# Slabs-first setup, a down matmul that writes token rows, an increment in place of a drain, and an earlier arrival of SyncE at a barrier

### What is the reference?

```python
def expert_choice_ffn(h, w_router, w_gate, w_up, w_down):
    B, N, D = h.shape
    cap = EC_CAPACITY_FACTOR * N // N_EXPERTS          # 2 * N // 16
    aff = jax.nn.softmax((h @ w_router).astype(jnp.float32), axis=-1)
    gate, idx = lax.top_k(jnp.swapaxes(aff, 1, 2), cap)
    xs = jax.vmap(lambda hb, ib: hb[ib])(h, idx)
    hid = jax.nn.silu(jnp.einsum("becd,edf->becf", xs, w_gate)) * jnp.einsum("becd,edf->becf", xs, w_up)
    ys = jnp.einsum("becf,efd->becd", hid, w_down) * gate[..., None].astype(h.dtype)
    return jax.vmap(lambda yb, ib: jnp.zeros((N, D), yb.dtype).at[ib.reshape(-1)].add(yb.reshape(-1, D)))(ys, idx)

def run_trunk(x, cond, ..., lb_all, p):
    for l in range(DEPTH):                              # 2
        mod = jax.nn.silu(cond) @ p["w_ada"][l] + p["b_ada"][l]
        sh1, sc1, g1, sh2, sc2, g2 = jnp.split(mod[:, None, :], 6, axis=-1)
        h = rms_norm(x, p["norm1_g"][l]) * (1 + sc1) + sh1
        y, (st_hg, st_ssd, st_ret) = mixer_block(h, s0, rope, lb_all[l], l, p)
        x = x + g1 * y
        h = rms_norm(x, p["norm2_g"][l]) * (1 + sc2) + sh2
        x = x + g2 * expert_choice_ffn(h, p["w_router"][l], p["w_gate"][l], p["w_up"][l], p["w_down"][l])
    return rms_norm(x, p["final_g"]), ...
```

### Which lines change?

Four parts. (1) Setup: the slabs are issued ahead of, and between, the constants; layer 0's `lb` is copied on the chip and no longer goes through DRAM; SyncE arrives at the first barrier before the second block of `w_in`, and block G has a semaphore of its own. (2) Experts: the down matmul has the hidden rows as weights and `w_down` as the moving operand, so that its result has tokens on the partitions. The 128 sample rows go in two halves of 512 columns; the 16 prompt rows go as four quarters of 256 columns, to partitions 0, 32, 64 and 96 of one bank. The transposes back and ScalarE's copies are gone; the prompt rows are scattered with four indirect DMAs of 1 KB rows, two ahead of the sample rows' scatter and two behind it. (3) GpSimd, which has waited for the landing of all scatters, increments the count of the sixth barrier in place of a drain. (4) SyncE arrives at the fifth barrier before it issues weights and meets the others behind them.

```diff
@@ SyncE, setup
+            load_early(0, 0)
+            sp.dma_start(cst[:, :], const_f).then_inc(const_in, 16)
+            sp.dma_start(a_mask, const_m).then_inc(const_in, 16)
+            load_early(0, 1)
+            for l in range(DEPTH):
+                sp.dma_start(a_lb[:, l, :], row_bc(hg_lb[l].rearrange("d w -> (d w)"), 512)).then_inc(lb_in, 16)
+            load_early(0, 2)
             load_vectors(0)
-            for i in range(4):
-                load_early(0, i)
+            load_early(0, 3)
+            sp.wait_ge(primed, 1)
             load_x(0, 0, 1)
+            load_w_in(0, "A")
             sp.wait_ge(dve_once, LB_DONE)
             sp.sem_inc(tick, 1)
-            for l in range(DEPTH):
-                sp.dma_start(lb_d[l], a_lbs[:, l].rearrange("p a b -> p (a b)")).then_inc(lb_in, 16)
+            sp.dma_start(lb_d[1], a_lbs[:, 1].rearrange("p a b -> p (a b)")).then_inc(lb_in, 16)
             arrive(sp)
-            load_w_in(0, "ABG")
-            sp.wait_ge(lb_in, 16 * 2 * DEPTH)
-            sp.sem_inc(tick, 1)
+            load_w_in(0, "B")
...
-                sp.dma_start(h_lb.rearrange("p a b -> p (a b)"), lb_d[l]).then_inc(sem["h_lb"], 16)
-                load_slab(l, 0, l * (NT - 1) + 1, 0)
-                load_x(l, 1, l * NT + 2)
+                    sp.wait_ge(lb_in, 48)
+                    sp.sem_inc(tick, 1)
+                    sp.dma_start(h_lb.rearrange("p a b -> p (a b)"), lb_d[l]).then_inc(lb_in, 16)
+                    load_slab(l, 0, l * (NT - 1) + 1, 0)
+                    load_x(l, 1, l * NT + 2)
+                else:
+                    load_x(l, 1, l * NT + 2)
+                    load_w_in(l, "G")
+                    load_slab(l, 0, l * (NT - 1) + 1, 0)
@@ SyncE, experts
+                arrive(sp)
                 if nl < DEPTH:
                     load_vectors(nl)
                     for i in range(4):
...
                 for p in range(2):
                     load_gate_up(l, p, p)
                     load_down(l, p, p)
-                barrier(sp, l, 5)
+                meet(sp, l, 5)
@@ TensorE
-            def down(n, m, p, next_n):
-                pe.wait_ge(sem["e_h"], by("e_h", n))
+            def down(n, m, p):
                 pe.wait_ge(sem[f"e_d{p}"], by(f"e_d{p}", m))
 
-                for ch in range(DC):
+                def token_rows(bk, c0):
                     for f in range(FC):
-                        o = (ch % 3) * (CAP_S + CAP_P)
-                        mm = pe.matmul(bank[:, DOWN_BANK[ch // 3], o:o + CAP_S + CAP_P], e_wd[p][:, f, ch * P:(ch + 1) * P], e_h[:, f, :],
+                        pe.wait_ge(sem["e_h"], by("e_h", n, f + 1))
+                        mm = pe.matmul(bank[:, bk, :], e_h[:, f, 0:CAP_S], e_wd[p][:, f, c0:c0 + 512], start=(f == 0), stop=(f == FC - 1))
+                    mm.then_inc(sem["e_dn"], 1)
+
+                token_rows(3, 0)
+                for f in range(FC):
+                    for g in range(4):
+                        mm = pe.matmul(bank[32 * g:32 * g + CAP_P, 6, 0:Q], e_h[:, f, CAP_S:], e_wd[p][:, f, Q * g:Q * (g + 1)],
                                        start=(f == 0), stop=(f == FC - 1))
-                    if ch % 3 == 2 or ch == DC - 1:
-                        mm.then_inc(sem["e_dn"], 1)
-
-                pe.wait_ge(sem["e_xta"], by("e_xta", next_n))
-                pe.wait_ge(sem["e_xtd"], by("e_xtd", next_n))
-                for ch in range(DC):
-                    if ch % 3 == 0:
-                        pe.wait_ge(sem["e_yt"], by("e_yt", n, ch // 3 + 1))
-                    mm = turn(bank[:, ch // 4, (ch % 4) * P:(ch % 4 + 1) * P], e_yt[:, ch, 0:CAP_S])
-                    if ch % 4 == 3:
-                        mm.then_inc(sem["e_bk"], 1)
-                for ch in range(DC):
-                    mm = turn(bank[0:CAP_P, 2 + ch // 4, (ch % 4) * P:(ch % 4 + 1) * P], e_yt[:, ch, CAP_S:])
-                mm.then_inc(sem["e_bk"], 1)
+                mm.then_inc(sem["e_dn"], 1)
+                token_rows(7, 512)
@@ ScalarE
-            def take_down(n):
...
@@ VectorE
+            step(dve.tensor_copy(h_lb, a_lbs[:, 0]))
...
+                dve.wait_ge(sem["e_dn"], by("e_dn", n, 1))
+                dve.scalar_tensor_tensor(out=e_y[:, 0:512], in0=bank[:, 3, :], scalar=e_g[:, 0:1],
+                                         in1=gate_row[:, 1, 1, 0:512], op0=ALU.mult, op1=ALU.mult).then_inc(sem["e_y"], 1)
+                dve.wait_ge(sem["e_dn"], by("e_dn", n, 2))
+                dve.scalar_tensor_tensor(out=e_yp[:, 0:Q], in0=bank[:, 6, 0:Q], scalar=e_g[:, 1:2],
+                                         in1=e_gq, op0=ALU.mult, op1=ALU.mult).then_inc(sem["e_y"], 1)
+                dve.wait_ge(sem["e_dn"], by("e_dn", n))
+                dve.scalar_tensor_tensor(out=e_y[:, 512:D], in0=bank[:, 7, :], scalar=e_g[:, 0:1],
+                                         in1=gate_row[:, 1, 1, 512:D], op0=ALU.mult, op1=ALU.mult).then_inc(sem["e_y"], 1)
@@ GpSimd
+                    quarters = x_d.rearrange("t (g c) -> (t g) c", g=4)
+                    def quarter(g):
+                        pool.indirect_dma_start(quarters, bass.IndirectOffsetOnAxis(ap=k_jp[0:CAP_P, g:g + 1].bitcast(U32), axis=0),
+                                                e_yp[32 * g:32 * g + CAP_P, 0:Q], None, compute_op=ALU.add)\
+                            .then_inc(sem["e_scp"], 16)
+
+                    quarter(0)
+                    quarter(1)
+                    pool.wait_ge(sem["e_y"], by("e_y", n))
+                    pool.sem_inc(tick, 1)
                     pool.indirect_dma_start(x_d, bass.IndirectOffsetOnAxis(ap=k_j[:, 0:1].bitcast(U32), axis=0), e_y, None, compute_op=ALU.add)\
                         .then_inc(sem["e_sc"], 16)
-                    pool.wait_ge(sem["e_y"], by("e_y", n))
-                    pool.sem_inc(tick, 1)
-                    pool.indirect_dma_start(x_d, bass.IndirectOffsetOnAxis(ap=k_j[0:CAP_P, 1:2].bitcast(U32), axis=0), e_yp[0:CAP_P, :], None, compute_op=ALU.add)\
-                        .then_inc(sem["e_scp"], 16)
+                    quarter(2)
+                    quarter(3)
...
                 pool.wait_ge(sem["e_sc"], by("e_sc", l * NE + NE))
                 pool.wait_ge(sem["e_scp"], by("e_scp", l * NE + NE))
                 pool.sem_inc(tick, 1)
-                barrier(pool, l, 6)
+                pool.sem_inc(phase_end, 1)
+                meet(pool, l, 6)
```

More of the change, by code:

```diff
@@ L321, in trunk @@
         s_diag = [v.rearrange("p (a b) -> p a b", b=P) for v in (r_gy, r_xn, r_junk)] + [r_ht]
-        DOWN_BANK = (3, 6, 7)
+        Q = D // 4
         take = carve(DC * (512 + 512 + 272))
@@ L336, in trunk @@
         e_yp = take(D)
-        e_yt = take(DC, CAP_S + CAP_P)
-        aff_two = [e_yt.rearrange("p a b -> p (a b)")[0:LISTS, 512 * i:512 * (i + 1)] for i in range(2)]
+        e_gq = e_yp[:, Q:2 * Q]
+        aff_rows = take(1024)
+        aff_two = [aff_rows[0:LISTS, 512 * i:512 * (i + 1)] for i in range(2)]
         k_v = take(P)[0:LISTS, :]
@@ L345, in trunk @@
         k_idx = take(2, NE)
+        k_row = take(4, NE)
+        k_jp = take(4)
         k_val = take(2, NE)
@@ L402, in trunk @@
             "h_T": 3, "h_ev1": 3 , "h_qk": 2, "h_tt": 8, "h_x": 14, "h_kc": 7, "h_kb": 2,
-            "h_lv": 8, "h_lc": 8, "h_dS": 2, "h_oe": 2, "h_qe": 1, "h_st": 48, "h_lb": 16,
+            "h_lv": 8, "h_lc": 8, "h_dS": 2, "h_oe": 2, "h_qe": 1, "h_st": 48,
             "z_in": 16, "u_mm": 1, "u_ev": 1, "z_mm": 3, "z_eZ": 1, "z_eK": 1, "z_eV": 1, "z_st": 32,
@@ L415, in trunk @@
             "e_w0": 32, "e_w1": 32, "e_d0": 16, "e_d1": 16, "e_ic": 1, "e_jc": 1, "e_gc": 1, "e_xg": 32, "e_xT": 3, "e_xtd": 2,
-            "e_xta": 1, "e_gu": 4, "e_sg": 4, "e_h": 4, "e_dn": 3, "e_yt": 3, "e_bk": 3, "e_y": 3, "e_sc": 16, "e_scp": 16,
+            "e_xta": 1, "e_gu": 4, "e_sg": 4, "e_h": 4, "e_dn": 3, "e_y": 3, "e_sc": 16, "e_scp": 64,
         }
-        for group in ("A", "BG", "U", "V", "ZK"):
+        for group in ("A", "B", "G", "U", "V", "ZK"):
             for tag in group:
@@ L481, in _ @@
         def _(sp):
-            sp.dma_start(cst[:, :], const_f).then_inc(const_in, 16)
-            sp.dma_start(a_mask, const_m).then_inc(const_in, 16)
             sp.dma_start(cond[:, :, 0], c_ctx.rearrange("(p c) -> p c", c=DC), allow_slow_non_contiguous=True).then_inc(cond_in, 16)
             sp.dma_start(cond[:, :, 1], c[0].rearrange("(p c) -> p c", c=DC), allow_slow_non_contiguous=True).then_inc(cond_in, 16)
-            for l in range(DEPTH):
-                sp.dma_start(a_lb[:, l, :], row_bc(hg_lb[l].rearrange("d w -> (d w)"), 512)).then_inc(lb_in, 16)
-            sp.wait_ge(primed, 1)
             def load_x(l, t, n):
@@ L839, in gate_up @@
                 for f in range(FC):
-                    if f == 0:
-                        pe.wait_ge(sem["e_yt"], before("e_yt", n))
-                    if f == 3:
+                    if f == 2:
```

(43 more changed lines are left out.)

### Where does the old version spend its time?

The page is one execution under the profiler, slowest core; times in us unless marked ns, Lnnn a source line. Parts: engine busy times, 40 slices in busy tenths (PEclk is TensorE's granted clock), DMA queues, the critical chain, the costliest instruction groups (busy, mean ns, idle before and its releaser), DMA issues.

```text
span 2884.3 us, 43390 instructions
## 1 busy us (share of the span) xinstructions
PE 2606.0 (90%) x16540; PEld 1925.8 (67%) x16540; DVE 1294.0 (45%) x2726; ACT 625.6 (22%) x1298; POOL 655.4 (23%) x740
## 2 busy tenths in 40 slices
PE   3999989999899499999969999999999956999994
PEld 1555566665565299999935566566655536999994
DVE  2455545556775612222125554555577743222222
ACT  1233322112211112112123332221121101121121
POOL 0000013444542012122100000444464401112111
PEclk8999999999899599999989999999999977999997
DMA  8433331212543778788643333211144345778774
GB/s 285 155 103 103 110 123 55 82 70 82 200 140 105 279 254 290 262 278 291 206 156 103 105 123 112 89 61 72 63 184 157 113 168 191 275 262 292 277 242 148
DMA packets 223146, 480.63 MB, mean 167 GB/s; under 512 B 26318, under 2 KB 78238, under 8 KB 220574
## 3 DMA queue, kind: packets, MB, share of 16 engines
q1 hardware_dynamic: 205502, 422.12, 41.2%
q0 software_dynamic: 11264, 37.76, 5.1%
q10 hardware_dynamic: 6240, 18.87, 1.8%
HBM read 395.07 MB, written 83.64 MB: 166 GB/s over the span
## 4 chain that ended last, share of the span: by engine, by line
PE 78%; DVE 9%; issue 4%; DMA 3%; SPq 3%; ACT 2%; POOL 1%; POOLq 1%; DVEq 0%; ACTq 0%
PE bank L813 22%; PE bank L846 18%; PE bank L857 9%; PE bank L820 7%; PE bank L784 6%; PE bank L906 6%; DVE work L1522 5%; PE bank L1010 3%; ACT work L1225 2%; PE bank L921 1%; PE bank L1144 1%; SPq L499 1%; PE bank L1061 1%; PE bank L800 1%; DMA work<-x_d 1%
## 5 line engine op out<-in xcount | busy, mean ns | idle before, releaser
L813 PE MATMUL bank<-work 128*128 128x512 f32 (+1 forms) x1728 | 740.5, 576 | 23.1 <-ACT work L1225 12.7
L813 PEld LDWEIGHTS bank<-work 128*128 128x128 f32 x1728 | 319.7, 193 | 341.8 <-issue 304.6
L1225 ACT ACTIVATE work<-bank 128x256 f32<-128x256 f32 (+6 forms) x716 | 285.7, 432 | 1084.2 <-PE bank L846 318.4
L846 PE MATMUL bank<-work 128*128 128x144 f32 x4096 | 511.6, 287 | 2.2 <-DVE work L1522 2.2
L846 PEld LDWEIGHTS bank<-work 128*128 128x128 f32 x4096 | 507.9, 191 | 3.0 <-issue 2.4
L1522 DVE TENSOR_TENSOR work<-work 128x256 f32<-128x256 f32 (+3 forms) x629 | 361.1, 603 | 191.3 <-PE bank L1010 104.2
L784 PE MATMUL bank<-cst,work 128*128 128x128 f32 (+3 forms) x1888 | 253.1, 284 | 139.6 <-DVE work L1982 36.3
L1225 ACT ACTIVATE work<-work 128x256 f32<-128x256 f32 (+3 forms) x247 | 169.1, 685 | 805.1 <-DVE work L1522 495.4
L784 PEld LDWEIGHTS bank<-cst,work 128*128 128x128 f32 (+3 forms) x1888 | 213.0, 144 | 185.1 <-issue 48.5
L1522 DVE TENSOR_TENSOR work<-bank,work 128x144 f32<-128x144 f32 (+2 forms) x218 | 90.1, 420 | 509.2 <-ACT work L1225 501.7
L906 PE MATMUL bank<-work 128*128 128x512 f32 x576 | 264.0, 612 | 5.3 <-ACT work L1225 2.2
(11 more groups left out here) (153 smaller groups left out, 2144.1 us busy)
## 6 DMA issues: line engine op xcount, KB each, us to landing
work<-in_w_gate_dram SPq DMA_DIRECT2D x32, 2048.0 KB, 8.4
work<-in_w_up_dram SPq DMA_DIRECT2D x32, 2048.0 KB, 13.3
work<-in_w_down_dram SPq DMA_DIRECT2D x32, 2048.0 KB, 12.3
work<-in_w_ada_dram SPq DMA_DIRECT2D x32, 1024.0 KB, 5.9
work<-sum_d SPq DMA_DIRECT2D x18, 1024.0 KB, 5.0
work<-in_w_ada_dram SPq DMA_DIRECT2D x8, 2048.0 KB, 12.8
work<-in_w_in_dram SPq DMA_DIRECT2D x8, 2048.0 KB, 15.7
hT_d<-work SPq DMA_DIRECT2D x18, 512.0 KB, 3.6
```

Source lines behind the costliest of these rows:

```text
L813: mm = pe.matmul(bank[:, bk, 0:w.shape[-1]], h[:, ch, :], w[:, ch, :], start=(ch == 0), stop=(ch == DC - 1))
L846: mm = pe.matmul(bank[:, 4 + f, o:o + CAP_S + CAP_P], w[:, ch, f * P:(f + 1) * P], e_xt[:, ch, :], start=(ch == 0), stop=(ch == DC - 1))
L1225: return act.activation(out, in_, func, **kw)
```

### How fast was the old version?

| | |
|---|---|
| time, median of three runs | 2887.17 us (2879.0 to 2888.27) |
| the profiled execution | 2886.46 us, span 2884.3 us |
| TensorE busy, share of the span | 90% |
| TensorE busy from 2500 to 2800 us, in the experts' phase of layer 1 | 300.00 of 300.00 us, granted clock 1.00 |
| DMA share in that stretch | 0.80, 277 GB/s |
| indirect gathers, one expert (2705 to 2735 us), from issue to landing | 6.1 us |
| first issue of a `w_ada` slab in the setup | 16.51 us |
| matmuls of the four slabs begin (L942) | 25.63, 30.98, 36.41, 41.78 us |
| modulation of layer 0 ready | 48 us |
| first turn of a normalised tile (L784), first projection (L813) | 62.08 us, 65.69 us |
| GpSimd's issue of the last two scatters of layer 1 | 2844.57 and 2846.49 us |
| first load of the final norm behind the barrier | 2856.50 us |
| first gate and up matmul of layer 0 | 1009.92 us |

### What happened to the run time?

Run time went down by 1.3%.

The kernel after took 2847.45 us (median of four runs, 2845.45 to 2850.86) against 2887.19 us before: 39.7 us less, a ratio of 0.9873 with a 95% interval of 0.9855 to 0.9891. The forecast was 2820 us, 2803 to 2845 us: the direction holds, the gain was put 27 us too high, and the time lies 2.5 us above the range. The profiled execution after has a span of 2843.3 us, 41.0 us less than the one before.

What follows compares the result with a forecast made beforehand. TensorE was taken to bound the experts' phase. Gains of 42 (experts), 17 (setup), 10 (drains) and 2 us (SyncE's arrival) sum to 71, giving 2816 us; 4 us added for late gathers gives 2820, range 2803 to 2845 us.

Steps and rivals of the forecast that it cites:

- the experts: Experts' phase, down matmul with its turns: 8.79 us in place of 10.09 an expert, 42 us less over 32 experts.
- the setup: Setup: first projection at an estimated 48 us in place of 65.69, 17 us less.
- the drains: Ends of layers 0 and 1: GpSimd's drain behind landed scatters, 5.29 us in layer 0 and as much in layer 1, goes: 10 us.
- the barrier: Layer 0, ahead of the experts: SyncE's early arrival at the fifth barrier is worth perhaps 2 us.
- late gathers: Experts' loop: two more indirect DMAs of about 1.35 us before the next gather make some experts wait; 4 us added.
- The wait for `lb`: Setup: the wait of 8.92 us for lb_d stood between the modulation and the first tile; part of the setup's 17 us.
- The slabs: Setup: issued some 12 us earlier, with about 3 MB ahead of the last one, they should end 7 to 9 us earlier.
- in a row: Rival, experts: sixteen-column matmuls one after another, 6.87 us in place of 1.92, kernel about 2975 us; chance of slower 0.05.

### Why the forecast had the direction right and the gain too large

The change made the kernel 39.7 us faster (0.9873, interval 0.9855 to 0.9891), chiefly because TensorE, which is busy without a gap in the experts' phase, spends 0.74 us less on each of 32 experts: 27.00 us an expert before, 26.26 after, 23.7 us in the traces from the first gate and up matmul to the last sample scatter of both layers. The turned down matmul alone made the kernel 17.7 us faster (0.9936, interval 0.9919 to 0.9952), less than that, since its extra scatters also lengthen GpSimd's drains by 3.93 us at the end of each layer. Second comes the setup: 14.5 us earlier at the first projection in the trace.

The forecast summed 42 us from the experts, 17 from the setup, 10 from the drains and 2 from the barrier, less 4 for late gathers: 67. Two terms failed: the experts' was 18 us too large, since busy times were added up for the old down and rows of other stages were taken for the new one, and the drains' 10 us did not come at all.

**The experts: 42 us forecast, 23.7 traced.** The forecast took down for 8.11 + 1.98 = 10.09 us, by adding the busy times of its rows, and the new one for 6.87 + 1.92 = 8.79. Added rows are not time on a path: a matmul's modelled end runs into the start of the next group. From start to start the old down with its turns took 9.85 us, 0.24 less than the sum. The Trainium skill, Perfetto Trace Analysis, Tensor Engine Instruction, says that the profiler estimates a matmul's end; this trace agrees: the row of the old down is 8.11 us long and its successor starts 7.95 us after it. In the other direction the new one took 9.11 us, 0.32 more than the forecast. With the sixteen narrow matmuls left out an expert took 24.21 us, so they cost 2.05 us where 1.92 was forecast: 1.85 for themselves and 0.20 for going from 128 columns of weights to 16 and back. The two wide halves took 7.06 us without them, where 6.87 had been read from the output projection. So 1.30 us an expert became 0.74; times 32 that is 18 us of the 27 missing.

**The drains: 10 us forecast, none gained.** The step said that the drain behind the landed scatters goes. At the end of layer 1 it did, 5.14 us less to the next load. At the end of layer 0 another barrier follows at once, and GpSimd arrives there with a drain too. It took over the wait, and it took 9.22 us in place of 5.29, so that stretch grew by 4.06 us. With that second drain turned into an increment as well, the first projection of layer 1 followed the last sample scatter by 17.10 us in place of 26.39, and the kernel took 2833.94 us (0.983 of before, interval 0.9811 to 0.9849). What sets the length was tested by one more drain ahead of the last expert's scatters, where GpSimd waits for VectorE anyway: the drain at the layer's end then took 0.47 us, behind the same five scatters. Five lengths were measured behind known counts of indirect DMAs since the last drain, with nothing else of GpSimd's running, and 0.05 us plus 0.082 us for each gives them all:

| indirect DMAs since the last drain | drain measured, us | 0.05 + 0.082 for each, us |
|---|---|---|
| 0 (the second of two barriers, before) | 0.05 | 0.05 |
| 5 (extra drain ahead of the last scatters) | 0.47 | 0.46 |
| 64 (16 experts, two gathers and two scatters) | 5.29 | 5.30 |
| 107 (the extra drain itself, from the end of GpSimd's work ahead of it) | 8.81 | 8.82 |
| 112 (16 experts, two gathers and five scatters) | 9.22 | 9.23 |

Packets do not fit: GpSimd's queue moved 5632 a layer before and 7168 after, 1.27 times as many, where the drain grew 1.74 times. Drains without indirect DMAs took 0.04 to 1.77 us, the longer ones close behind GpSimd's computing, so the table holds where GpSimd has nothing else to finish.

So the change raised the price of the drain by its extra scatters while it moved it, and at the end of layer 1 it moved too. There GpSimd's next drain is the one that closes the program: it took 10.93 us in place of 1.77, 9.16 more behind the 112 indirect DMAs, and was the last to end. Of the 2.45 us that the program's last stretch grew by, this explains about 1.6: SyncE's last wait is 1.8 us in place of 0.2, and it is 0.2 again with the drain put back at the end of layer 1 and with the extra drain. The other 0.9 is a longer wait for the last store (3.4 us in place of 2.5), which all five kernels built on the whole change show, with a drain at the end of layer 1 or without; its cause stays open. Together the drains gave -5.14 + 4.06 + 1.6, half a microsecond lost where 10 were forecast.

**The setup: 17 us forecast, 14.5 traced.** The wait for `lb` went as forecast. The first projection was forecast at 48 us and came at 51.16. The slabs were expected 7 to 9 us earlier, and the matmul of the last began 4.2 us earlier. SyncE reaches that slab's issue only after 9.13 us at issues of `lb` and 5.97 us at the vectors. That these issues are to blame was not tried: the DMA engines moved 376 GB/s from 5 to 37.5 us, so the bytes ahead of the last slab fill the time as well. Before, they had moved 48 GB/s from 10 to 17 us and 368 GB/s from then until that matmul; the new order filled that gap. With the setup alone the median fell by 8.8 us (0.9968, interval 0.9954 to 0.9982), less than the trace gives.

**What was right.** TensorE did bound the experts' phase. The narrow matmuls ran four abreast: in a row they would have cost about 6.87 us an expert, and the kernel would have been slower. The feared late gathers did not come: the second gather of an expert is issued 8.84 us behind the start of gate and up in place of 6.67, and TensorE is still busy 200.00 of 200.00 us in the loop, so the 4 us set aside were not needed.

**What stays open.** What SyncE's early arrival gave, forecast at 2 us, is not shown. From top-k to the first gate and up matmul of layer 0 it took 53.01 us before, where SyncE did come last to the barrier, and 51.53 after. But with the turned down matmul alone it took 51.63 and with the setup alone 51.75, both with SyncE's arrival at its old place.

The parts measured alone do not reach 39.7 us: down's 17.7 with its two longer drains (2 x 3.93) given back is 25.6, the setup adds 8.8, and the layers' ends and the program's end lose 1.4 (4.06 - 5.14 + 2.45), in all 33.0. The intervals of the two parts are 9.5 and 8 us wide, so the missing 6.7 us may be no more than their scatter. From the first projection of layer 1 to its first expert the traces took 942.9 us before, 945.9 with down alone, 940.5 with the setup alone and 939.4 after. The 3.5 us between the first and the last are no more than executions differ by: from the first projection of layer 0 to its top-k, five kernels with the same code up to there took 888.6 to 894.6 us.

### What carries over to other kernels?

Price a stretch of a saturated engine from the start of one group to the start of the next, not by adding busy times: here the sum was 0.24 us too long for 9.85, which 32 repeats made 7.7 us. Before a drain is taken out, look for the next one on the same engine, down to the one that closes the program, and count what has been issued since the last: the wait moved there each time, and here it grew with every indirect DMA that the rest of the change added. A drain can stand where its engine waits anyway; that was worth about 9 us here.

### What did the runs show of the hardware?

GpSimd's drain took 0.082 us for each indirect DMA issued since its last drain, after all of them had landed: 9.22 us behind 112, 5.29 behind 64, 0.47 behind 5. Where a drain was left out, the next one took its length over: 9.67 us in place of 0.52 at the second barrier of layer 1, 10.93 in place of 1.77 at the program's end. At the former it delayed nothing that could be seen, since TensorE was busy.

Sixteen matmuls of 16 columns of weights and 256 moving columns, to partitions 0, 32, 64 and 96, took 1.85 us at granted clock 1.00, about a quarter of the 6.87 us that the same columns take at full width; going over to them and back cost another 0.20 us.
